# Unread multiplications of the identity at 13 places of the attention stage

### What does this kernel compute?

```python
def swept_attention(q, k, v, scale, chunk_causal, cum_logf=None):
    ...
    for i in range(S // Q_BLOCK):
        ...
        logits = jnp.einsum('bqhd,bkhd->bhqk', q[:, q0:q1], k[:, :kv_end]).astype(jnp.float32) * scale
        ...
        p = jax.nn.softmax(logits, axis=-1).astype(v.dtype)
        outs.append(jnp.einsum('bhqk,bkhd->bqhd', p, v[:, :kv_end]))
```

### Which lines change?

In front of 13 places of TensorE's program in the attention stage, a few matmuls are added, 58 in all: the 128x128 identity times the identity, repeated to 256 columns. Their result is written to a bank that is not read before something else overwrites it. In front of `weigh` it is the bank of windows that the next `row` will take; elsewhere it is the bank of scores that step n + 1 will take, and TensorE first waits until the exponentials of step n - 2 have read it. Nothing else changes.

```diff
+    UNREAD = {("row", 15): 7, ("first", 26): 5, ("first", 37): 5, ("weigh", 44): 5, ("first", 50): 4, ("weigh", 56): 3,
+              ("second", 60): 3, ("first", 61): 2, ("space", 71): 4, ("space", 72): 3, ("row", 81): 8, ("first", 86): 3, ("space", 94): 6}
...
+                def unread(place, n):
+
+                    times = UNREAD.get((place, n), 0)
+                    if not times:
+                        return
+                    if place == "weigh":
+                        bank = s_bank(("row", n // PB + 1, 0))
+                    else:
+                        pe.wait_ge(probs_ready, n - ST + 2)
+                        bank = st_ps[(n + 1) % ST]
+                    for _ in range(times):
+                        nc.tensor.matmul(bank[:, 0:2 * P], ident[:, :], ident[:, :].unsqueeze(1).to_broadcast([P, 2, P]), start=True, stop=True)
...
                         for w in WIN_AT.get(b, ()):
+                            unread(("first", "second")[w % 2], n)
                             window(i + 1, w)
                     if GATE_AT <= n < GATE_AT + 2:
                         turn_gated(n - GATE_AT)
+                    unread("space", n)
                     state_space(n)
                     if b == LAG + 1 and i + 1 < NH:
+                        unread("row", n)
                         row(i + 1)
                     if n >= LAG:
+                        unread("weigh", n)
                         weigh(n - LAG)
```

### What does the profiler show before the change?

The page is one execution under the profiler, slowest core; times in us unless marked ns, Lnnn a source line. Parts: engine busy times, 40 slices in busy tenths (PEclk is TensorE's granted clock), DMA queues, the critical chain, the costliest instruction groups (busy, mean ns, idle before and its releaser), DMA issues. The chain is left out here.

```text
span 931.3 us, 12218 instructions; the slowest of 8 cores (899.4 to 931.3 us)
## 1 busy us (share of the span) xinstructions
PE 856.1 (92%) x4378; PEld 694.7 (75%) x4378; DVE 501.7 (54%) x1141; ACT 423.7 (45%) x709; POOL 202.5 (22%) x224
## 2 busy tenths in 40 slices
PE   5889998899999999999999889899888798897988
PEld 4667886688888888888887368677777677675866
DVE  3678887643433333333335522756736756764592
ACT  4678586633433343333435313363453554462450
POOL 3103652211111111111100341343253252320000
PEclk9999999999999999999999856798789999898989
DMA  7976899524242415243320672433444457513731
GB/s 188 295 221 208 274 279 296 196 81 137 91 141 98 159 58 171 74 144 101 127 92 36 183 202 55 109 85 90 108 84 105 102 121 219 162 24 116 245 136 46
DMA packets 66596, 131.74 MB, mean 141 GB/s; under 512 B 6072, under 2 KB 36536, under 8 KB 64584
## 3 DMA queue, kind: packets, MB, share of 16 engines
q1 hardware_dynamic: 62728, 118.46, 43.1%
q0 software_dynamic: 3808, 12.51, 4.4%
HBM read 96.14 MB, written 34.80 MB: 141 GB/s over the span
## 5 line engine op out<-in xcount | busy, mean ns | idle before, releaser
L1777 ACT ACTIVATE at_probs<-at_st 128x512 f32<-128x512 f32 (+1 forms) x96 | 49.5, 526 | 139.7 <-PE at_st L1637 74.4
L1883 DVE TENSOR_REDUCE at_chunk_max<-at_s 128x1 f32<-128x512 f32 x96 | 65.1, 691 | 77.0 <-PE at_s L1607 41.1
L1637 PE MATMUL at_st<-at_q,at_k 67*128 67x64 f32 (+7 forms) x512 | 105.6, 344 | 0.4 <-DVEq L1897 0.4
L1654 PE MATMUL at_o<-at_probs,at_v 128*66 128x64 f32 (+3 forms) x512 | 99.2, 332 | 4.7 <-issue 4.7
L934 POOL TENSOR_TENSOR ke_x<-key_xT,ke_x 128x1024 fp32r<-128x1024 f32 x15 | 35.8, 2389 | 265.1 <-ACT ke_x L1033 265.1
L1637 PEld LDWEIGHTS at_st<-at_q,at_k 67*128 67x128 f32 (+1 forms) x512 | 86.6, 214 | 7.7 <-issue 1.6
L113 PE MATMUL ow_blk<-ow_w_rest,ow_x_lead 128*128 128x512 f32 (+1 forms) x176 | 71.9, 409 | 21.6 <-DVE ow_w_rest L584 21.5
L1654 PEld LDWEIGHTS at_o<-at_probs,at_v 128*66 128x66 f32 x512 | 62.4, 153 | 21.1 <-issue 12.6
L1131 DVE RECIPROCAL key_rstd<-key_rstd 128x1 f32<-128x1 f32 x16 | 2.6, 164 | 131.1 <-ACT key_rstd L1040 131.0
L475 ACT ACTIVATE ow_w_lead<-ow_w_raw,gain 128x512 fp32r<-128x512 f32 (+1 forms) x88 | 55.7, 696 | 33.8 <-DMA ow_w_raw<-in_w_own 24.1
L114 PE MATMUL ow_blk<-ow_w_lead,ow_x_lead 128*128 128x512 f32 (+1 forms) x176 | 70.3, 399 | 0.0
(11 more groups left out here) (412 smaller groups left out, 2008.6 us busy)
## 6 DMA issues: line engine op xcount, KB each, us to landing
ow_w_raw<-in_w_own SPq DMA_DIRECT2D x40, 512.0 KB, 7.5
w_mix<-in_w_mix SPq DMA_DIRECT2D x20, 512.0 KB, 6.5
key_xT<-in_xT SPq DMA_DIRECT2D x16, 512.0 KB, 5.3
key_tok<-in_x SPq DMA_DIRECT2D x16, 512.0 KB, 5.9
key_w<-in_w_key SPq DMA_DIRECT2D x24, 256.0 KB, 6.0
scratch_fv<-ke_fv_out SPq DMA_DIRECT2D x16, 264.0 KB, 2.1
scratch_mv<-ke_mv_out SPq DMA_DIRECT2D x16, 264.0 KB, 2.1
at_v<-scratch_fv SPq DMA_DIRECT2D x4, 1056.0 KB, 8.1
```

Of the source, the lines that this page charges most:

```text
L1637: ins = nc.tensor.matmul(out, k[0:f, ks].bitcast(F32), q[0:f, qs].bitcast(F32), start=True, stop=not diagonal)
L1654: ins = nc.tensor.matmul(out, values[i // 2 % 2][:, kt, i % 2, :], probs[:, n % RING, ps], start=kt == 0, stop=kt == NT - 1)
L1777: nc.scalar.activation(probs[:, n % RING, 0:cols], st_ps[n % ST][:, 0:cols], ACT.Exp).then_inc(probs_ready, 1)
L1883: v.tensor_reduce(chunk_max[r, i % 2, t, w:w + 1], s_ps[use % 2][r, :], AX.X, ALU.max).then_inc(s_out, 1)
```

### How long did it take before?

| what | before |
|---|---|
| time, two runs | 920.21 and 994.99 us, median 957.6 us |
| the profiled execution's time | 933.02 us |
| its span on the slowest core (core 5) | 931.3 us |
| spans of the 8 cores | 899.4 to 931.3 us |
| mean granted TensorE clock of the cores | 0.941 (core 5) to 0.967 (core 2) |
| TensorE busy, core 5 | 856.1 us, 92% of the span |
| VectorE busy | 501.7 us, 54% |
| ScalarE busy | 423.7 us, 45% |
| GpSimd busy | 202.5 us, 22% |

### What was predicted before the run?

TensorE was taken as busy longest, with VectorE ending its waits. 15 us of half-clock time avoided, 11 us of it reaching the end, less 3 us given back, made 8 us off 920.2 us: 912 us, range 897 to 938 us.

### Did it help?

The edit saved 0.78% of the run time.

The changed kernel is faster by 0.8%: the ratio of its timed runs to those of the kernel before is 0.9922, with a 95% interval of 0.9898 to 0.9947 (executions in which one die of the chip ran at a lower clock are left out of it, and of the ratios and medians of the experiments). Over all 35 runs its median is 920.68 us, against 925.53 us in 34 runs of the kernel before. 0.0078 x 925.5 us is 7.2 us, with an interval from 4.9 to 9.4 us.

The account below looks back on a forecast made before the run.

Parts of the forecast that it names:

- the time would come down by 8 us: Whole kernel: 11 us gained less 3 us given back, 8 us off the lower timed run's 920.2 us, giving 912 us.
- 47 us were spent at half clock: TensorE from 590 to 850 us: mean clock 0.91 means 47 us at half clock, so at most about 23 us to win.
- two thirds of it would be avoided: Attention stage: two thirds of the half-clock time counted as avoided by the unread matmuls, 15 us.
- three quarters of the clock's gain would reach the end: Of the 15 us, three quarters reach the kernel's end, 11 us, because VectorE's waits absorb the rest.
- exposed unread matmuls would take 3 us more: Unread matmuls running past their wait's end, or in front of work that could have gone on, give back 3 us.
- a term of 4 us for the waits: The part of the 15 us that VectorE's waits absorb, leaving 11 us at the kernel's end.
- the unread matmuls would cost 17 us at 0.3 us each: Attention stage: 58 added matmuls of 256 columns, about 0.3 us each, 17 us in all, against some 33 us of idle TensorE.
- the waits might be elsewhere on other cores: Strongest opposing case: waits move by core, the clock falls as before, half of 17 us is exposed; about 929 us.

### Why was the prediction right?

The main cause of the 0.8% is TensorE's clock. In the attention stage of the kernel before, TensorE stood still in front of 13 instructions, 29.3 us together, waiting for VectorE at eleven of them and for ScalarE at two. The longest took 3.9 us at the first place and 3.8 to 5.9 us, by core, at another, and behind seven or eight of these standstills on each core its clock fell from full to half (2.4 to 1.2 GHz). With unread matmuls in the standstills the clock stays up: from the first place to the end of the attention stage (called the stretch here) the mean core spent 45.2 us at half clock before and 4.3 us after, and TensorE's own work there went from 225.9 to 206.4 us. With the added semaphore waits alone and no matmuls, the half-clock time was 50.8 us and the kernel's time 0.9997 of that of before, so nothing else of the change counts. With the same matmuls behind the waits the 3.9 us standstill was back and 30.3 us were spent at half clock. The kernel's own work was nearly as fast as with them in front (205.3 us), because 19.7 us of the half-clock time passed under the unread matmuls; but their 37.2 us then stood in no wait, and the stretch was 11.8 us longer than in the kernel before.

- That the time would come down by 8 us, from 920.2 to 912 us: the ratio of 0.9922 is 7.2 us. The direction and the size held. The median of 920.68 us is higher than 912 us because the 920.2 us that the sum started from was the lower of only two runs; the median of 34 is 925.53 us.
- That 47 us were spent at half clock and were worth at most 23 us: it was 45.2 us on the mean core (41.0 to 51.2 us by core). The clock gave back 19.5 us for 41 us, close to one half (17.1 us if overlaps of unread matmuls with the kernel's own are counted to the latter). The Trainium skill puts the loss at the throttled time times one less the clock's share (TensorE: Matmul & The Clock Gate, Terms); by that rule, an estimate, 41 us are worth 20.5 us, and the trace about agrees, with 19.5 us.
- That two thirds of it would be avoided, 15 us: this was too low. Nine tenths were, 19.5 us. One fall stayed on seven of the eight cores, at step 38, where a new standstill of 1.2 us follows close on the filled one of step 37, and on one core another at step 82, behind 2.3 us of standstill that were left at step 81.
- That three quarters of the clock's gain would reach the end, and that exposed unread matmuls would take 3 us more: here the sizes were off, and in the other direction. Only half reached the end, because standstill and unread matmuls together grew by 9.7 us, most of it waits for VectorE (up to 2.4 us of it are overlaps with the kernel's own matmuls). 6.0 us of it are waits at other places, most of which had none: with TensorE faster, VectorE is the engine that comes last there. 3.7 us are at the 13 places, where TensorE now arrives sooner. With 16.9 us less work for VectorE, waits and unread matmuls of the changed kernel together took 33.0 us and not 42.3 us, and the stretch 13.0 us less (the kernel before with the same work cut stood still for 26.6 us, so 6.4 us of the growth stayed there, mostly unread matmuls wider than the shortened waits; at eight of the 13 places no wait was left behind them). So this loss was named, with a term of 4 us for the waits and 3 us for exposed matmuls, and it was 9.7 us, most of it of the first kind.
- That the unread matmuls would cost 17 us at 0.3 us each: this step was wrong. They took 27.4 us, 0.47 us each. The profile's row of the older ones, of 512 columns, says "x18" for 9 matmuls, since each stands as two rows, and I divided by 18. Divided by 9 it would have been 0.6 us for half the columns, too high, because 5 of the 18 rows ran at or near half clock (1.06 to 1.20 us each, where the others took 0.59 to 0.67 us). Doubling the first group added 3.02 us for 7 more, 0.43 us each. The Trainium skill has true float32 go through the array in four passes (FP8 and Floating Point Precision, TensorE Precision Notes); 256 columns in four passes at 2.4 GHz are 0.427 us by that, an estimate with which the trace agrees. The mistake did no harm, because the places were wide enough: at all places but one (step 86) the unread matmuls ended before the wait did.
- That the waits might be elsewhere on other cores, so that half of the unread work would be exposed and the kernel slower, 929 us: it didn't happen. At nine of the 13 places the waits of the kernel before are the same on all eight cores to within 0.03 us, 3.9 us at step 15 on each; at steps 61, 72, 81 and 86 they differ, by 0.9 to 2.0 us. A kernel with twice the unread matmuls at each place shows what exposed ones cost: with 25.0 us more of them the stretch was 8.1 us longer.

So that the forecast of 8 us came so close owes something to luck, as errors cancelled: too little from the clock, too much of it reaching the end.

What stays open: the stage became 9.9 us shorter on the mean core in one execution of each kernel, and the timed runs have 7.2 us, with 9.4 us as the upper bound. Where the last 0.5 to 5 us stay was not settled.

### What carries over to other kernels?

Where an engine must stand still for another, its time is free, and matmuls whose result nobody reads can buy the clock with it, if they end before the wait does: half as many of them brought 7.6 of 9.9 us here, twice as many only 1.8 us, and the same number behind the waits lost 11.8 us, though the kernel's own work was then nearly as fast. Before counting on the whole gain, look at which engine comes last once TensorE is faster; here about half of 19.5 us turned into waits, most of them for VectorE, and the work to cut next is VectorE's; with 16.9 us less of it the stretch was 13.0 us shorter. The unread matmuls then have to be counted anew, as at eight of the 13 places they were wider than the wait that was left. Count instructions, not rows, when a cost is taken from a group of the profile.

### What did the runs show of the hardware?

With the standstills filled to the brim (116 unread matmuls instead of 58), all eight cores took 256.7 us for the stretch, with 3.9 or 4.0 us of standstill each, where those of the kernel before took 255.8 to 261.5 us. Most of the spread between cores in this stage came from where the clock fell, and how long for.

On the two chips where the experiments ran, the granted clock of two cores at a time was 0.81 at times in the front stage and in the merge stage, but never from the first of the 13 places to the end of the attention stage. So a value between 0.50 and 1.00 need not be a mix of the two; 0.81 is a third level. The kernel with only the added waits, core 3 and then core 4, and then the kernel before in its own profiled execution, core 3, all from 43 to 77 us:

```profile
43.00:77.00 34.00, 34.00 (x129) 27.50 (x128) 25.60 (x48) 28.03 (x43) 2.17 (x4) 0.81 0.78 254
```

```profile
43.00:77.00 34.00, 31.51 (x128) 24.46 (x127) 27.11 (x52) 24.66 (x37) 2.17 (x4) 0.95 0.82 246
```

```profile
43.00:77.00 34.00, 30.20 (x128) 23.15 (x127) 26.58 (x48) 24.86 (x37) 2.16 (x4) 1.00 0.77 243
```

The Trainium skill tells of a peak-current limit that takes a die to 13/16 of the clock, 81%, once three of its cores run dense matmuls (TensorE: Matmul & The Clock Gate, Seeing it yourself). The number agrees with the 0.81. That a whole die goes there does not: in that execution cores 2 and 3 were at 0.81 from 42.0 us on for 35.7 us without a break, while cores 0 and 1 of the same die were so for shorter times, and the cores of the other die not at all in the front stage. It shows in all six profiled executions on these chips and in neither of the two of the kernels before and after, and it stands outside the stretch that the comparisons use.
